# Eight scatters in flight, each on its own semaphore, in place of groups of four and sixteen

## Chip, core and metric

The kernel runs on one core of one Trainium2 chip. The metric is the device time in microseconds (us) of one execution. Before the change it is 3953.62 us, the median of three runs (3953.6 to 3955.76).

## The reference, cut to what matters

One layer of a transformer-like trunk over 1024 tokens of 1024 features: a mixing stage (attention heads beside a recurrent group), a cross-attention to 256 memory tokens, and a product-key expert layer ("PEER"), which is the last stage and the one that the change is in.

```python
q = (hn @ w_query).reshape(B, S, PEER_HEADS, 2, PEER_HALF)
s = jnp.einsum('bshpd,hpkd->bshpk', q, sub_keys)          # 2 x 128 scores for each head
v1, i1 = lax.top_k(s[..., 0, :], 16)
v2, i2 = lax.top_k(s[..., 1, :], 16)
cand = v1[..., :, None] + v2[..., None, :]
cv, ci = lax.top_k(cand.reshape(B, S, 8, 256), 16)
expert = e1 * 128 + e2                                    # one of 16384 experts
gate = jax.nn.softmax(cv, axis=-1)
...
pre = jnp.einsum('tkd,td->tk', expert_u[it], xt)          # 8 heads x 16 experts for each token
act = jax.nn.gelu(pre) * gt
out = jnp.einsum('tk,tkd->td', act, expert_v[it])
```

## The kernel before

All stages run one after another on one core. The last one, `peer_stage`, takes the time from about 1395 us to the end. It treats the eight tiles of 128 tokens in two ways.

**Dense tiles** (tiles 0 to 5, 768 tokens). TensorE computes the hidden values of all 16384 experts for them, 128 experts to a block, in 128 blocks (`block_in`, L2115, 48 matmuls of 384 columns a block). VectorE takes the low part of each block of weights first (`low_in`, L2409), so TensorE can be at most a block ahead of it. The hidden values go through Gelu on ScalarE and to `hidden_d` in HBM. Then comes the output product in two passes of 128 blocks, three tiles to a pass (`block_out`, L2206, 18 matmuls of 512 columns a block). Each block of a pass loads three things on SP's queue: the experts' output rows, the hidden values, and the gates from `gates_d` (`load_out`). VectorE multiplies hidden by gates (L2536) and splits both operands (L2544, L2548).

`gates_d` is a dense array of 16384 experts by 1024 tokens, zero at the start. The 16 chosen gates of each token and head are scattered into it by GpSimd (POOL): one indirect DMA for each k of the 16, 128 single elements each (L2095). A unit is one head of one tile; there are 48 dense units, so 768 scatters. The first five heads (`WRITTEN = 5`) write plainly, VectorE having added the gates of equal experts of the earlier heads; the last three add in the DMA (`ALU.add`). Units 0 to 23 are tiles 0 to 2 and must be in HBM before pass 0 loads its gates, units 24 to 47 are tiles 3 to 5 and must be there before pass 1: `load_out` waits for that at the first block of each pass (L1998). In units 0 to 14 and 24 to 38 POOL issues four scatters and waits until all have landed; in the others it issues 16 and waits.

**Looked-up tiles** (tiles 6 and 7, 256 tokens). Their 256 (token tile, head, k) slots are rows of experts fetched by POOL (`look_up`, L2078): one indirect DMA brings 128 rows of 8 KB, 1 MB in all, and VectorE does both products by itself: the hidden value (`row_hidden`, L2514) and the weighted sum (`row_sums`, L2529). VectorE's program fixes the block at which each pair of rows is used: `group_slot` places rows 0 to 147 at two rows for one and a half blocks of the first product, from its block 12 on; rows 148 to 175 at two rows for 8.5 blocks of pass 0, from its block 13; the other 80 at two rows for three blocks of pass 1. The rows lie in a ring of 8 buffers up to row 147, then in a ring of 6, and POOL waits for `row_used` before it writes a buffer again. Row 148 also waits for the last block of the first product.

POOL's queue carries both: the table `ROWS_BY` and `rows_by(i, k)` say how many rows are to be looked up by the time that unit i has issued its scatter k. In units 24 to 31 that is 4 rows for each unit, in units 15 to 23 it is 7, in units 32 and 33 none, from 34 to 46 about 2.

The chosen experts come from VectorE (`choose`, in pieces laid on fixed blocks by `unit_pieces`); `idx_ready` tells POOL that a unit's indices are there. A dense unit of heads 1 to 4 costs VectorE more than the others, as it also looks for experts that earlier heads chose (L2500, L2502).

## Time and profile before

| | |
|---|---|
| median of 3 runs | 3953.62 us |
| the profiled execution, device time | 3955.76 us |
| its span, first to last instruction | 3954.2 us |
| granted TensorE clock, mean | 0.967 |
| PE busy | 3657.3 us (92%) |
| VectorE busy | 2720.8 us (69%) |
| POOL busy | 1632.0 us (41%) |
| scatters (L2095) | 768, 1040.8 us busy, first at 1459.0, last at 3379.7 us |
| lookups (L2078) | 256, first at 1679.2 us |
| first product (L2115) | 1613.3 to 2804 us |
| output passes (L2206) | pass 0 from 2804 to about 3381 us, pass 1 to 3944 us |

The span is that of the slowest (here the only) core. A busy POOL in these lines is the time in which it writes the descriptors of an indirect DMA; the transfer itself is not in it.

### The profile page before, as it was taken

The page shows a single profiled execution, that of the slowest core. Times are in us where ns is not written, and L with a number is a line of the kernel's source. Part 1 is how long each engine was busy: PE and PEld are TensorE (multiplying, and loading weights), DVE is VectorE, ACT ScalarE, POOL GpSimd, SP SyncE. Part 2 cuts the span into 40 slices and gives each one's busy share as a digit, 9 for nine tenths or more (in the row PEclk, how much of TensorE's full clock was granted, in tenths as well). Part 3 has the DMA queues.
Part 4 walks back from the last instruction along what each step waited for, and adds up shares of the span by engine and source line. Part 5 has one row for each costly group of instructions (what it writes and reads, how often), then busy time and mean ns, then how long its engine had stood idle before and what let it go on. Part 6 is the DMA issues. An engine that isn't in the chain of part 4 may idle for free.

```text
span 3954.2 us, 55399 instructions
## 1 busy us (share of the span) xinstructions
PE 3657.3 (92%) x19324; PEld 3162.2 (80%) x19324; DVE 2720.8 (69%) x5322; ACT 1250.8 (32%) x1831; POOL 1632.0 (41%) x1352
## 2 busy tenths in 40 slices
PE   8989799998998999899999999877989999899999
PEld 6854498887876778899999999877877877678887
DVE  5443377774133268679988899776798666589997
ACT  3013344442122221333333333222344333333334
POOL 1023222231101115555668787655555777312220
PEclk9989899999999999999999999888999999899999
DMA  3259400002310143277788888555678989799997
GB/s 115 95 191 399 168 20 19 19 9 80 101 43 0 43 135 91 82 251 247 245 311 272 285 264 270 199 195 183 217 257 262 291 260 273 277 351 396 397 394 270
DMA packets 322465, 788.63 MB, mean 199 GB/s; under 512 B 83232, under 2 KB 191776, under 8 KB 288416
## 3 DMA queue, kind: packets, MB, share of 16 engines
q1 hardware_dynamic: 210208, 451.28, 33.4%
q0 software_dynamic: 112128, 336.01, 25.2%
q8 instruction: 35, 0.57, 0.1%
q14 instruction: 94, 0.77, 0.1%
HBM read 643.09 MB, written 144.05 MB: 199 GB/s over the span
## 4 chain that ended last, share of the span: by engine, by line
PE 23%; POOL 16%; issue 9%; DVE 8%; DMA 6%; DVEq 2%; ACT 1%; SPq 0%; POOLq 0%; ACTq 0%
POOL gates_d L2095 14%; PE peer_ps L2206 10%; PE peer_ps L2115 10%; DMA gates_d<-peer_gates,peer_idx 3%; PE peer_ps L2129 2%; DMA peer_gat<-gates_d 2%; DVE peer_acc L2529 1%; DVEq L2422 1%; DVE peer_ul L2409 1%; POOL late_rows L2078 1%; POOL rows L2078 1%; POOL peer_rows L2078 1%; DVE rows L2514 1%; DVE peer_rows L2514 0%; DMA peer_rows<-in_expert_uv,peer_idx 0%
## 5 line engine op out<-in xcount | busy, mean ns | idle before, releaser
L2095 POOL DMA_INDIRECT gates_d<-peer_gates,peer_idx x768 | 1040.8, 1355 | 462.6 <-issue 219.8
L2115 PE MATMUL peer_ps<-high,peer_uh 128*128 128x384 f32 x2048 | 532.3, 341 | 89.9 <-DVE peer_ul L2409 83.9
L2115 PE MATMUL peer_ps<-low,peer_uh 128*128 128x384 f32 x2048 | 527.1, 338 | 0.0
L2115 PE MATMUL peer_ps<-high,peer_ul 128*128 128x384 f32 x2048 | 526.6, 338 | 0.0
L2115 PEld LDWEIGHTS peer_ps<-high,peer_uh 128*128 128x128 f32 x2048 | 375.5, 192 | 98.6 <-issue 86.6
L2115 PEld LDWEIGHTS peer_ps<-low,peer_uh 128*128 128x128 f32 x2048 | 376.8, 191 | 0.0
L2115 PEld LDWEIGHTS peer_ps<-high,peer_ul 128*128 128x128 f32 x2048 | 376.2, 191 | 0.0
L2206 PE MATMUL peer_ps<-peer_vh,peer_ah 128*128 128x512 f32 x1026 | 321.7, 395 | 28.8 <-DVE peer_al L2548 27.1
L2078 POOL DMA_INDIRECT late_rows<-in_expert_uv,peer_idx x108 | 147.6, 1367 | 438.6 <-DVE peer_acc L2529 369.3
L2206 PE MATMUL peer_ps<-peer_vh,peer_al 128*128 128x512 f32 x1026 | 318.9, 392 | 0.0
L2206 PE MATMUL peer_ps<-peer_vl,peer_ah 128*128 128x512 f32 x1026 | 318.6, 392 | 0.0
L2206 PEld LDWEIGHTS peer_ps<-peer_vh,peer_ah 128*128 128x128 f32 x1026 | 191.5, 189 | 78.8 <-DVE peer_al L2548 38.1
L2206 PEld LDWEIGHTS peer_ps<-peer_vl,peer_ah 128*128 128x128 f32 x1026 | 194.4, 189 | 41.2
L2206 PEld LDWEIGHTS peer_ps<-peer_vh,peer_al 128*128 128x128 f32 x1026 | 194.1, 189 | 41.0
L2206 PE MATMUL peer_ps<-peer_uh,peer_ah 128*128 128x512 f32 x510 | 160.9, 397 | 27.7 <-DVE peer_al L2548 23.2
L2254 ACT ACTIVATE peer_uh<-peer_raw 128x1024 fp32r<-128x1024 f32 x96 | 101.5, 1058 | 250.7 <-PE peer_ps L2115 238.4
L2304 ACT ACTIVATE peer_ah<-peer_act_in 128x384 fp32r<-128x384 f32 x171 | 88.7, 519 | 235.8 <-DVE peer_act_in L2536 225.0
L2206 PE MATMUL peer_ps<-peer_uh,peer_al 128*128 128x512 f32 x510 | 160.5, 396 | 0.0
L2206 PE MATMUL peer_ps<-peer_ul,peer_ah 128*128 128x512 f32 x510 | 159.5, 394 | 0.0
L2409 DVE TENSOR_TENSOR peer_ul<-peer_raw,peer_uh 128x1024 fp32r<-128x1024 f32 x96 | 117.3, 1222 | 57.8 <-ACT peer_uh L2254 52.2
L2514 DVE CUSTOM_DVE_ANT_0 late_rows<-late_rows,peer_xrow 128x1024 f32<-128x1024 f32 x108 | 128.3, 1220 | 37.9 <-DMA late_rows<-in_expert_uv,peer_idx 37.9
L2254 ACT ACTIVATE peer_uh<-first_raw 128x1024 fp32r<-128x1024 f32 x48 | 50.8, 1059 | 311.7 <-PE peer_ps L2115 290.8
(474 smaller groups left out, 7674.0 us busy)
## 6 DMA issues: line engine op xcount, KB each, us to landing
peer_raw<-in_expert_uv SPq DMA_DIRECT2D x170, 512.0 KB
gates_d<-mla_zeros POOLq DMA_DIRECT2D x128, 512.0 KB
hidden_d<-peer_hid SPq DMA_DIRECT2D x128, 384.0 KB
peer_raw<-in_expert_u SPq DMA_DIRECT2D x86, 512.0 KB
first_raw<-in_expert_uv SPq DMA_DIRECT2D x86, 512.0 KB
peer_act_in<-hidden_d SPq DMA_DIRECT2D x171, 192.0 KB
peer_gat<-gates_d SPq DMA_DIRECT2D x171, 192.0 KB
first_raw<-in_expert_u SPq DMA_DIRECT2D x42, 512.0 KB
```

Source lines behind the costliest of these rows:

```text
L2078: pool.indirect_dma_start(buffer[:, :], None, expert_uv, bass.IndirectOffsetOnAxis(ap=idx[:, n, k:k + 1], axis=0)).then_inc(ready, 16)
L2095: pool.indirect_dma_start(gates_flat, bass.IndirectOffsetOnAxis(ap=idx[:, n, k:k + 1], axis=0), gates[:, n, k:k + 1], None, compute_op=ALU ...
L2115: last = nc.tensor.matmul(ps[i][:, a, 0:HD], w[:, cols], x[:, kc, a * HD:(a + 1) * HD], start=(kc == 0 and w is uh[i % 2] and x is high), ...
L2129: last = nc.tensor.matmul(ps[i][:, a, :], w[:, cols], x[:, kc, a * HALF:(a + 1) * HALF], start=(kc == 0 and w is uh[i] and x is high), sto ...
L2206: last = nc.tensor.matmul(ps[n % 4][:, a, :], x[:, i * P:(i + 1) * P], w[:, a * HALF:(a + 1) * HALF], start=(first_block and x is ah[r] an ...
L2254: nc.scalar.activation(uh[b % 2][:, :], raw[b % 3][:, :], ACT.Copy).then_inc(u_high, 1)
L2304: nc.scalar.activation(ah[q % RING][:, 0:n], act_in[q % 3][:, 0:n], ACT.Copy).then_inc(a_high, 1)
L2409: nc.vector.tensor_tensor(ul[b % 2][:, :], raw[b % 3][:, :], uh[b % 2][:, :].bitcast(F32), ALU.subtract).then_inc(u_low, 1)
L2422: dve.drain()
L2514: nc.vector.tensor_tensor_reduce(out=buffer[:, 0:D], in0=buffer[:, 0:D], in1=xrow[row_place(p)[0]][:, :], scale=1.0, scalar=0.0, op0=ALU.m ...
L2529: nc.vector.scalar_tensor_tensor(out=acc[tile][:, :], in0=rows(p)[0][:, D:2 * D], scalar=pre[:, p:p + 1], in1=acc[tile][:, :], op0=ALU.mul ...
```

## The change

The single semaphore `landed` becomes eight, one for each place in a ring (`ON_THE_WAY = 8`). A scatter with the running number s = 16i + k waits until scatter s - 8 has landed, and for nothing else but its indices. The waits for whole groups of four and of sixteen go. The lookups, which in units of the first five heads were issued right after such a group wait, now follow the scatter behind which `rows_by` puts them, in all units. The wait for `idx_ready` moves to the head of the unit, ahead of its lookups. The two waits of `load_out` and the last one of POOL go over the eight semaphores.

```diff
-TOGETHER = 4
+ON_THE_WAY = 8
...
-        landed = st.sem("landed")
+        landed = [st.sem(f"landed{i}") for i in range(ON_THE_WAY)]
...
                     scattered = sum(len(x) for x in PASSES[:p + 1]) * PH * TOPK
-                    sp.wait_ge(landed, 16 * scattered)
+                    for i in range(ON_THE_WAY):
+                        sp.wait_ge(landed[i], 16 * scattered // ON_THE_WAY)
...
             for i, n in enumerate(dense):
                 head, tile = units[n]
-                together = TOGETHER if head < WRITTEN else TOPK
+                pool.wait_ge(idx_ready, n + 1)
                 for k in range(TOPK):
-                    if k % together == 0 and i + k:
-                        pool.wait_ge(landed, 16 * (i * TOPK + k))
-                        for p in range(turn, rows_by(i, k)):
-                            look_up(p)
-                        turn = max(turn, rows_by(i, k))
-                    if k == 0:
-                        pool.wait_ge(idx_ready, n + 1)
+                    turns, place = divmod(i * TOPK + k, ON_THE_WAY)
+                    if turns:
+                        pool.wait_ge(landed[place], 16 * turns)
                     pool.indirect_dma_start(gates_flat, bass.IndirectOffsetOnAxis(ap=idx[:, n, k:k + 1], axis=0),
                                             gates[:, n, k:k + 1], None,
-                                            compute_op=ALU.bypass if head < WRITTEN else ALU.add).then_inc(landed, 16)
-                    if head >= WRITTEN:
-                        for p in range(turn, rows_by(i, k)):
-                            look_up(p)
-                        turn = max(turn, rows_by(i, k))
+                                            compute_op=ALU.bypass if head < WRITTEN else ALU.add
+                                            ).then_inc(landed[place], 16)
+                    for p in range(turn, rows_by(i, k)):
+                        look_up(p)
+                    turn = max(turn, rows_by(i, k))
             for p in range(turn, SLOTS):
                 look_up(p)
-            pool.wait_ge(landed, 16 * len(dense) * TOPK)
+            for i in range(ON_THE_WAY):
+                pool.wait_ge(landed[i], 16 * len(dense) * TOPK // ON_THE_WAY)
```

## Rows read from the trace of the kernel before

**Rows 1.** The page: the chain that ended last, by line.

```profile
POOL gates_d L2095 14%; PE peer_ps L2206 10%; PE peer_ps L2115 10%; DMA gates_d<-peer_gates,peer_idx 3%; PE peer_ps L2129 2%; DMA peer_gat<-gates_d 2%; DVE peer_acc L2529 1%; DVEq L2422 1%; DVE peer_ul L2409 1%; POOL late_rows L2078 1%; POOL rows L2078 1%; POOL peer_rows L2078 1%; DVE rows L2514 1%; DVE peer_rows L2514 0%; DMA peer_rows<-in_expert_uv,peer_idx 0%
```

**Rows 2.** Busy time by stretch, all engines: PE, PEld, DVE, ACT, POOL, clock, DMA share, GB/s.

```profile
1660.00:2450.00 790.00, 776.71 (x4460) 774.51 (x4459) 684.99 (x1676) 267.34 (x366) 551.42 (x389) 1.00 0.81 264
2450.00:2804.00 354.00, 283.23 (x1505) 278.51 (x1505) 248.73 (x596) 92.99 (x127) 210.74 (x192) 0.89 0.57 191
...
3050.00:3384.00 334.00, 322.21 (x1425) 265.51 (x1423) 204.84 (x287) 112.88 (x158) 254.72 (x151) 0.98 0.89 263
3384.00:3600.00 216.00, 195.00 (x833) 157.56 (x834) 170.42 (x239) 76.80 (x116) 38.87 (x32) 0.95 0.96 355
3600.00:3927.00 327.00, 327.00 (x1444) 270.71 (x1443) 302.65 (x427) 128.47 (x193) 69.08 (x47) 1.00 0.99 381
```

**Rows 3.** Waits of VectorE, 2450 to 2804 us.

```profile
DVE peer_rows L2514 <- DMA peer_rows<-in_expert_uv,peer_idx: 37.8, 9, 8.6
DVE rows L2514 <- DMA rows<-in_expert_uv,peer_idx: 37.3, 8, 8.0
```

**Rows 4.** Waits of POOL, 2450 to 2804 us, the two longest for a landing.

```profile
POOL rows L2078 <- DMA gates_d<-peer_gates,peer_idx: 40.2, 15, 3.5
POOL peer_rows L2078 <- DMA gates_d<-peer_gates,peer_idx: 39.5, 16, 3.9
```

**Rows 5.** POOL in order of time: first scatters of units 24 and 32, and one lookup.

```profile
2458.51 2.01 POOL L2095 DMA_INDIRECT gates_d<-peer_gates,peer_idx  x1 [1.65 <-DMA gates_d<-peer_gates,peer_idx]
...
2605.97 0.97 POOL L2078 DMA_INDIRECT rows<-in_expert_uv,peer_idx  x1 [3.19 <-DMA gates_d<-peer_gates,peer_idx]
...
2754.04 0.97 POOL L2095 DMA_INDIRECT gates_d<-peer_gates,peer_idx  x1 [0.30 <-issue]
```

**Rows 6.** Windows of L2095 alone: POOL busy (count), clock, DMA share, GB/s.

```profile
2458.00:2754.00 296.00, 137.01 (x128) 0.89 0.58 196
1700.00:1950.00 250.00, 107.29 (x92) 1.00 0.73 250
2050.00:2450.00 400.00, 244.80 (x138) 1.00 0.88 275
```

**Rows 7.** Windows of L2078 alone.

```profile
2458.00:2754.00 296.00, 37.86 (x32) 0.89 0.58 196
2050.00:2450.00 400.00, 80.73 (x61) 1.00 0.88 275
```

**Rows 8.** L2409, VectorE: its window over ten blocks, and the starts of blocks 80 and 125.

```profile
2179.40:2262.60 83.20, 12.26 (x10) 1.00 0.89 278
...
2312.60 1.22 DVE L2409 TENSOR_TENSOR peer_ul<-peer_raw,peer_uh 128x1024 fp32r<-128x1024 f32 x1
...
2780.85 1.22 DVE L2409 TENSOR_TENSOR peer_ul<-peer_raw,peer_uh 128x1024 fp32r<-128x1024 f32 x1 [5.16 <-ACT peer_uh L2254]
```

**Rows 9.** VectorE in order of time: the indices of unit 33 are written.

```profile
2475.76 0.18 DVE L2502 TENSOR_TENSOR peer_gates<-peer_gates,peer_e 128x16 f32<-128x16 f32 x1
```

**Rows 10.** A lookup on the chain, from issue to landing; row 52's wait on POOL.

```profile
2496.34 5.85 DMA peer_rows<-in_expert_uv,peer_idx
...
2036.77 1.42 POOL L2078 DMA_INDIRECT peer_rows<-in_expert_uv,peer_idx  x1 [1.08 <-DVE peer_acc L2529]
```

**Rows 11.** Waits of POOL, 2050 to 2450 us, for a landing.

```profile
POOL gates_d L2095 <- DMA gates_d<-peer_gates,peer_idx: 16.1, 7, 3.4
```

**Rows 12.** Waits of VectorE for rows, 1900 to 2000 us and 2804 to 3384 us.

```profile
DVE peer_rows L2514 <- DMA peer_rows<-in_expert_uv,peer_idx: 9.1, 2, 6.2
...
DVE late_rows L2514 <- DMA late_rows<-in_expert_uv,peer_idx: 37.9, 7, 9.7
```

**Rows 13.** Start of pass 1: PE's first product, VectorE's wait for gates, PE at speed again.

```profile
3390.89 1.22 PE L2206 MATMUL peer_ps<-peer_uh,peer_ah 128*128 128x512 f32 x2 [10.28 <-DVE peer_al L2548]
...
3388.06 0.56 DVE L2536 TENSOR_TENSOR peer_hid<-peer_hid 128x384 f32<-128x384 f32 x1 [21.27 <-DMA peer_hid<-gates_d]
...
3407.10 0.72 PE L2206 MATMUL peer_ps<-peer_uh,peer_ah 128*128 128x512 f32 x2
```

## The prediction

> **What bounds the kernel now.** I read the page's chain first [rows 1]. POOL's scatters hold 14% of it, as much as any matmul line, although POOL is busy for only 41% of the span. So somewhere TensorE waits for POOL. The windows say where [rows 2]: from 1660 to 2450 us PE is busy for 776.7 of 790 us, from 2450 to 2804 us for only 283.2 of 354 us, and pass 1 is short of full speed in its first 200 us and full afterwards.
>
> The window that loses most is read next. VectorE waits there 37.8 + 37.3 = 75.1 us for rows of experts [rows 3]. The rows come from POOL, and POOL waits in its turn, ahead of each lookup, for the last group of four scatters to land [rows 4]; the row of 2605.97 us shows one such wait, 3.19 us [rows 5]. POOL does not wait for its own inputs: the indices of unit 33 are written at 2475.8 us [rows 9], while POOL reaches unit 32 only at 2754.0 us [rows 5].
>
> The loss can be put in numbers. Eight units, 24 to 31, take 2458.5 to 2754.0 us, 36.9 us each [rows 5], and bring four rows each. VectorE's program wants four rows in three blocks. At full speed PE takes 83.2 us for ten blocks, so 25.0 us for three [rows 8]. POOL is 12 us too slow for each unit. That is why blocks 80 to 125 take 468.2 us [rows 8] and not 45 x 8.32 = 374.4, a loss of 93.9 us. Of it 75.1 us are waits for rows; the other 18.8 us are VectorE's own work, since the dense units of heads 3 and 4 fill more than three blocks.
>
> **What the change does to POOL.** In this stretch POOL's own work is 137.0 us for 128 scatters and 37.9 us for 32 lookups [rows 6, 7], with 0.30 us between two instructions [rows 5]. One unit then costs (137.0 + 37.9)/8 + 20 x 0.30 = 27.9 us, and the rest of the 36.9, 9.0 us, is waiting for landings. With eight on the way a scatter waits for one issued eight scatters earlier, at least 8 x 1.37 = 11 us before. A lookup, 1 MB on the same queue, has landed 5.85 us after its issue [rows 10], and the single waits in these rows are 3 to 4 us [rows 4], so this wait will mostly be over when POOL comes to it. I take the 9.0 us a unit as gone.
>
> The price after the change is bounded by two other windows. Where DMA is busier (share 0.73) a scatter takes 107.3/92 = 1.17 us [rows 6], and at a share of 0.88 a lookup takes 80.7/61 = 1.32 us [rows 7]. That gives 16 x 1.47 + 4 x 1.62 = 30.0 us a unit. The bounds are 27.9 and 30.0; VectorE's need, freed of row waits, is (468.2 - 75.1)/45 x 3 = 26.2 us. POOL is still slower than its consumer by 1.7 to 3.8 us a unit, 14 to 30 us over the eight.
>
> What covers this is the lead at unit 24. The ring of eight rows lets POOL be eight rows, six blocks or 50 us, ahead of the sums; less 5.85 us for the landing some 44 us. It was at that limit before unit 15 too: row 52 waited for VectorE [rows 10]. In units 15 to 23 the adding scatters cost 244.8/138 = 1.77 us, so a unit is 16 x 2.07 + 7 x 1.62 = 44.5 us [rows 6, 7], plus 16.1 us of landing waits over the 8.6 units in that window [rows 11], 1.9 us each. VectorE's need is seven rows, 43.7 us. The lead shrinks by at most 9 x 0.8 = 7 us to 37 after the change; before it shrank by 9 x 2.7 = 24 us. 37 covers 14 to 30, so I forecast no wait for rows at all in this product. Eight in flight in place of sixteen costs nothing here: eight adds are over 16 us of issue.
>
> **The sum.** (1) Waits for rows in 2450 to 2804: -75.1. The 18.8 us of VectorE's stay. (2) The same wait of 9.1 us at 1900 to 2000 us [rows 12]: units 12 to 14 were late by the same drains, and VectorE is full there, so -9. (3) Late rows in pass 0, 37.9 us of waits [rows 12]. Rows 148 on came late because POOL ran some 280 us behind the indices; now it comes to row 148 when the first product ends. From row 154 on the ring of six holds it to VectorE's pace, three pairs ahead. In the first 50 blocks of pass 0 VectorE still chooses experts beside the output work and should be the bound, so the one wait there, about 6 us, comes back in full. Later PE hides some, being fed from a ring of three blocks: it idles for 11.8 us of 334 in all [rows 2]. I take -6 and -10. (4) The start of pass 1. Its gates wait for all 768 scatters: VectorE waits 21.3 us, PE idles 10.3 and is at speed again only at 3407.1 us [rows 13]. That is 26.5 us from the end of its last product (3390.9 less 10.3), for two tiles' work, 12 products at 327/1444 = 0.23 us [rows 2] and 32 small ones, some 6 us; so 20 us are lost. Some remains, as the fourth tile's bank must be copied out first (L2555, 4.2 us of PE's wait): -15. (5) Eight lookups were issued back to back as the scatters ended. Six of them will now have been done in pass 0. PE is idle for 21 us of 3384 to 3600 at 355 GB/s, and not at all from 3600 on at a DMA share of 0.99 [rows 2]. Of the part that is not in (4), 0 to 18 us, I take -8.
>
> The sum is -123. Against the profiled execution's 3955.8 us that gives 3833 us; its own time is 2 us above the median of the runs, and I say 3832.
>
> Costed at nothing: seven more waits of SP at the head of each pass, and 768 waits already satisfied (lookups with satisfied waits show the same 0.30 us gap). The wait for row 148 now stands in unit 34, ahead of that unit's remaining scatters and of all later ones. What is behind it is needed only at pass 1. By the ring of six the last row before unit 47 is released near block 99 of pass 0, at 2720 + 99 x 4.4, or 3155 us; unit 47 takes 16 x 2.07 = 33 us, and pass 0 ends near 3381 - 100 = 3281: some 93 us of cover.
>
> **The rivals.** (a) The landing waits only shrink. Scatters and 1 MB lookups share one queue, and if a scatter behind two or three rows lands after 12 us or more, POOL waits again. At 33 to 35 us a unit it is 7 to 9 us short of VectorE, 56 to 72 less the lead of 37: 19 to 35 us of waits return, 3852 to 3868 us. Against it: waits of 3 to 4 us with only four in flight. (b) The transfers take it back. The Trainium skill, DMA: Bandwidth & Descriptors, section Issuing engines are not separate DMA queues, says that all DMAs share the same 16 engines, so quicker issue alone moves no bytes quicker. In the rows the stretch has room: share 0.57 at 191 GB/s [rows 2], and the pace it should reach is that of 2050 to 2450 us, 0.88 at 275 GB/s [rows 6], where PE lost almost nothing. In pass 1 the engines are full, and (5) and half of (3) may give nothing: -107 or less, about 3850 us. (c) No change: the pace is set by how fast the queue drains, and the wait moves from the group to the place. That would need 36.9/16 = 2.3 us for each scatter; in units 15 to 23 the same queue takes seven rows and 16 scatters in 46 us. 3954 us. (d) Slower: a lookup blocked on `row_used` now stands in front of scatters that pass 1 needs. It decides once the scatters end 93 us later than my estimate. Each 10 us beyond that cost 10, and it takes 120 more to eat the gain, 220 us in all: say 3965 us. The row ring would have to be released 25 blocks later than its program says. (e) More: POOL's lead is larger and pass 1 recovers fully, 3812 us.
>
> **Chances.** Forecast 0.60, its own range 3815 to 3850; (a) 0.18, (b) 0.10, (c) 0.03, (d) 0.03, (e) 0.06. The measurement can't tell less than 0.2%, 8 us, from no change. Faster 0.94, same 0.03, slower 0.03. The range takes in (b), (e) and most of (a): 3808 to 3875.
>
> **What would show it.** Units 24 to 31 at 26 to 30 us each, without groups of four; no wait of L2514 for rows between 2400 and 2720; the first product ending near 2720 with PE idle only by VectorE; late rows never waited for; POOL waiting for VectorE's sums (L2529) instead; scatters over well before pass 1, whose first gates come at once. Wrong would be: landing waits of POOL still tens of us, rows waited for at blocks 110 to 122, or a pass 1 that still loses its first 20 us.

## The result

The changed kernel takes 4123.1 us (median of four runs, 4107.5 to 4139.9); the kernel before takes 3953.6 us beside it (3951.9 to 3955.8). The ratio is 1.0429, with a 95% interval of 1.0387 to 1.0471: slower by 4%, where 3832 us and a gain of 3% were forecast. The range of 3808 to 3875 us does not hold it.

### The profile page after: what moved, and what is told of

It reads as the page before. It is cut to its first block, busy times and chain, and to the rows that moved or that the text cites. A ratio compares the mean times of both kernels' runs of the same rounds, so it can differ in the third digit from the quotient of the medians.

```text
span 4125.9 us, 55419 instructions
## 1 busy us (share of the span) xinstructions
PE 3726.8 (90%) x19324; PEld 3179.5 (77%) x19324; DVE 2721.9 (66%) x5322; ACT 1250.5 (30%) x1831; POOL 1618.7 (39%) x1352
## 4 chain that ended last, share of the span: by engine, by line
PE 42%; issue 8%; DMA 6%; DVE 6%; DVEq 2%; ACT 1%; another core or an unknown queue 1%; SPq 1%; ACTq 0%
PE peer_ps L2113 25%; PE peer_ps L2204 11%; PE peer_ps L2127 5%; DMA peer_hid<-gates_d 4%; DMA peer_gat<-gates_d 3%; DVEq L2420 1%; PE peer_ps L2150 1%; DVE peer_acc L2527 1%; DVE late_rows L2512 1%; DVE peer_act_in L2534 1%; ACT peer_uh L2300 0%; DVE peer_al L2546 0%; DVEq L2526 0%; SPq L1995 0%
## 5 line engine op out<-in xcount | busy, mean ns | idle before, releaser
L2113 PE MATMUL peer_ps<-high,peer_uh 128*128 128x384 f32 x2048 | 540.9, 343 | 44.6 <-issue 38.0
L2113 PE MATMUL peer_ps<-high,peer_ul 128*128 128x384 f32 x2048 | 538.9, 342 | 39.9 <-issue 39.7
L2113 PE MATMUL peer_ps<-low,peer_uh 128*128 128x384 f32 x2048 | 540.2, 343 | 34.4 <-issue 33.9
L2113 PEld LDWEIGHTS peer_ps<-high,peer_uh 128*128 128x128 f32 x2048 | 379.8, 193 | 58.7 <-issue 53.0
L2113 PEld LDWEIGHTS peer_ps<-high,peer_ul 128*128 128x128 f32 x2048 | 380.5, 193 | 50.3 <-issue 50.1
L2113 PEld LDWEIGHTS peer_ps<-low,peer_uh 128*128 128x128 f32 x2048 | 380.8, 193 | 48.0 <-issue 47.8
L2079 POOL DMA_INDIRECT late_rows<-in_expert_uv,peer_idx x108 | 142.1, 1315 | 626.1 <-DVE peer_acc L2527 510.1
L2204 PE MATMUL peer_ps<-peer_vh,peer_ah 128*128 128x512 f32 x1026 | 324.1, 397 | 36.9 <-DVE peer_al L2546 26.7
L2204 PE MATMUL peer_ps<-peer_vh,peer_al 128*128 128x512 f32 x1026 | 320.3, 393 | 6.1 <-issue 6.1
L2204 PE MATMUL peer_ps<-peer_vl,peer_ah 128*128 128x512 f32 x1026 | 319.7, 393 | 3.9 <-issue 3.7
L2204 PEld LDWEIGHTS peer_ps<-peer_vh,peer_ah 128*128 128x128 f32 x1026 | 190.5, 189 | 92.1 <-DVE peer_al L2546 43.4
L2204 PEld LDWEIGHTS peer_ps<-peer_vh,peer_al 128*128 128x128 f32 x1026 | 194.2, 189 | 49.1 <-issue 8.0
L2204 PEld LDWEIGHTS peer_ps<-peer_vl,peer_ah 128*128 128x128 f32 x1026 | 194.8, 190 | 47.1 <-issue 5.8
L2204 PE MATMUL peer_ps<-peer_uh,peer_ah 128*128 128x512 f32 x510 | 159.6, 394 | 9.7 <-DVE peer_al L2546 6.5
L2204 PE MATMUL peer_ps<-peer_ul,peer_ah 128*128 128x512 f32 x510 | 158.8, 392 | 6.6 <-issue 6.6
L2407 DVE TENSOR_TENSOR peer_ul<-first_raw,peer_uh 128x1024 fp32r<-128x1024 f32 x48 | 58.8, 1224 | 160.4 <-ACT peer_uh L2252 159.1
L2204 PE MATMUL peer_ps<-peer_uh,peer_al 128*128 128x512 f32 x510 | 158.6, 392 | 5.9 <-issue 5.9
L2079 POOL DMA_INDIRECT rows<-in_expert_uv,peer_idx x76 | 91.7, 1206 | 183.0 <-DVE peer_acc L2527 123.7
```

Of the source, the lines that this page charges most:

```text
L2079: pool.indirect_dma_start(buffer[:, :], None, expert_uv, bass.IndirectOffsetOnAxis(ap=idx[:, n, k:k + 1], axis=0)).then_inc(ready, 16)
L2113: last = nc.tensor.matmul(ps[i][:, a, 0:HD], w[:, cols], x[:, kc, a * HD:(a + 1) * HD], start=(kc == 0 and w is uh[i % 2] and x is high), ...
L2204: last = nc.tensor.matmul(ps[n % 4][:, a, :], x[:, i * P:(i + 1) * P], w[:, a * HALF:(a + 1) * HALF], start=(first_block and x is ah[r] an ...
L2407: nc.vector.tensor_tensor(ul[b % 2][:, :], raw[b % 3][:, :], uh[b % 2][:, :].bitcast(F32), ALU.subtract).then_inc(u_low, 1)
```

## The profile after

In the changed kernel the scatter is line 2092 (before 2095), the lookup 2079 (2078), the matmuls of the first, second and last part of the stage 2127 (2129), 2113 (2115) and 2204 (2206), those of the scores 2150, VectorE's row sums 2512 and 2527 (2514 and 2529). The page's chain, which stood at POOL's scatters in [rows 1], now runs through TensorE:

```profile
PE peer_ps L2113 25%; PE peer_ps L2204 11%; PE peer_ps L2127 5%; DMA peer_hid<-gates_d 4%; DMA peer_gat<-gates_d 3%; DVEq L2420 1%; PE peer_ps L2150 1%; DVE peer_acc L2527 1%; DVE late_rows L2512 1%; DVE peer_act_in L2534 1%; ACT peer_uh L2300 0%; DVE peer_al L2546 0%; DVEq L2526 0%; SPq L1995 0%
```

Stretches between fixed times, as in [rows 2], would compare different work here. So the stage is cut where TensorE passes from one part to the next: the head products, the expert blocks (L2113), the two output passes (L2204). Columns as in [rows 2]; first the kernel before:

```profile
1395.00:1613.00 218.00, 210.34 (x1030) 177.16 (x1031) 171.74 (x518) 48.13 (x68) 86.06 (x82) 0.98 0.36 112
1613.00:2804.00 1191.00, 1101.07 (x6210) 1092.44 (x6209) 956.73 (x2310) 378.47 (x512) 789.92 (x607) 0.96 0.72 235
2804.00:3945.00 1141.00, 1084.19 (x4708) 886.68 (x4706) 904.49 (x1520) 421.38 (x618) 497.17 (x336) 0.98 0.90 310
```

And the changed kernel:

```profile
1393.00:1700.00 307.00, 237.03 (x1031) 189.28 (x1032) 171.55 (x517) 46.78 (x67) 114.02 (x115) 0.83 0.26 78
1700.00:2961.00 1261.00, 1142.05 (x6208) 1104.01 (x6207) 957.16 (x2310) 378.64 (x512) 758.11 (x585) 0.93 0.67 222
2961.00:4117.00 1156.00, 1086.29 (x4709) 879.99 (x4708) 905.31 (x1521) 422.45 (x618) 487.20 (x324) 0.97 0.89 306
```

The same matmuls take 89, 70 and 15 us longer, 174 in all, against 4125.9 - 3954.2 = 171.7 us between the spans. TensorE's idle time grows from 154.4 to 258.6 us and its busy time by 69.8 us. Two things lengthen the busy time, and no run parts them: the granted clock falls to 0.83 and 0.93, and a matmul that comes alone has a longer row (0.48 us for one of 384 columns below, where 290 in a row take 50 us, 0.17 us each).

What ends TensorE's idle time is new (total, times, longest):

```profile
PE peer_ps L2113 <- issue: 111.6, 118, 2.3
PE peer_ps L2127 <- issue: 54.1, 39, 2.9
PE peer_ps L2204 <- issue: 35.1, 23, 2.2
...
PE peer_ps L2150 <- issue: 12.0, 8, 2.2
```

"Issue" is time for which the profile shows no wait at all: no data, no semaphore, no bank. There were 2 us of it in the kernel before, and there are 213 us now; 207 of them come as many gaps close together, with another within 5 us. The rest of its idle time is 46 us where it was some 152, so about 107 us of the old waits are gone (some of them perhaps only covered, since a TensorE without instructions waits for nobody). VectorE's waits for rows, 75.1 us in [rows 3], are not in the list at all, and POOL waits for its consumer in place of landings (510.1 us in the line below, 369.3 us in the kernel before):

```profile
POOL late_rows L2079 <- DVE peer_acc L2527: 510.1, 44, 42.4
```

The idle time has a place. POOL in order of time at the first scatters, and in the middle of a long run of them:

```profile
1457.12 1.07 POOL L2092 DMA_INDIRECT gates_d<-peer_gates,peer_idx  x1 [67.18 <-DVE peer_idx L2481]
...
2845.64 0.96 POOL L2092 DMA_INDIRECT gates_d<-peer_gates,peer_idx  x1 [0.31 <-issue]
2846.91 0.96 POOL L2092 DMA_INDIRECT gates_d<-peer_gates,peer_idx  x1 [0.30 <-issue]
```

TensorE inside that run and at its end; POOL's last scatter of it starts at 2873.5 us:

```profile
2845.57 0.48 PE L2113 MATMUL peer_ps<-low,peer_uh 128*128 128x384 f32 x1 [1.64 <-issue]
2848.36 0.48 PE L2113 MATMUL peer_ps<-high,peer_ul 128*128 128x384 f32 x1 [2.31 <-issue]
...
2879.16 1.39 PE L2113 MATMUL peer_ps<-high,peer_ul 128*128 128x384 f32 x2 [0.22 <-issue]
```

And 50 us of that run beside 50 us with adding scatters and lookups:

```profile
2828.00:2878.00 50.00, 10.54 (x23) 6.51 (x23) 0.00 (x0) 0.00 (x0) 35.47 (x37) 0.50 0.02 0
2200.00:2250.00 50.00, 50.00 (x290) 50.00 (x289) 44.64 (x109) 17.09 (x24) 42.38 (x26) 1.00 0.87 272
```

The reader is to see three things. POOL starts a plain scatter every 1.27 us without a break. TensorE does 23 matmuls where it does 290 elsewhere, and recovers within 6 us of the start of the last scatter. And almost nothing is being moved meanwhile: a DMA share of 0.02. VectorE and ScalarE do nothing in that window, for their next block of weights waits for TensorE's matmuls (L2251); so TensorE starves here without any work beside it but POOL's. The kernel before never shows this; its groups of four ended in a wait for the landing.

## The experiments

The first four runs ask what in a run of scatters does it: how fast they are issued (theory 1) or how many are on the way (theory 2).

**Two on the way.**

```diff
-ON_THE_WAY = 8
+ON_THE_WAY = 2
```

> The changed kernel with two scatters on the way in place of eight. A scatter of the kernel before is on the chip some 2.4 us from its start to its landing (its 0.96 us, then the 1.43 us for which POOL waits at the end of a group of four), and POOL starts one every 1.27 us, so two on the way hardly slow POOL. Theory 1 (the rate: plain scatters issued every 1.27 us without a break hold up the start of instructions on the other engines): 4080 to 4140 us, PE again idle some 200 us for 'issue' at its three product lines. Theory 2 (the depth: it takes more than two scatters queued): 3830 to 3960 us and under 30 us of such idle time.

Measured: 4146.4 us, ratio 1.0488 (1.0443 to 1.0533). The time is near what theory 1 said (6 us above its range), and its reason is not there: TensorE idles for 3 us for issue. In its place VectorE waits for rows:

```profile
DVE late_rows L2512 <- DMA late_rows<-in_expert_uv,peer_idx: 120.4, 13, 15.5
DVE rows L2512 <- DMA rows<-in_expert_uv,peer_idx: 95.0, 22, 8.6
DVE peer_rows L2512 <- DMA peer_rows<-in_expert_uv,peer_idx: 86.8, 20, 9.1
```

Two on the way slow POOL, against what the expectation held: its indirect transfers start 1.72 us apart over the first 32 and 2.1 to 2.2 us apart where lookups stand among them. So this kernel changed depth and pace together and tells them not apart; the two losses are near each other in size by chance.

**A pause behind every fourth plain scatter, and behind each.** In the second kernel the condition on `k` is left out and the count is 3.

```diff
                     pool.indirect_dma_start(...).then_inc(landed[place], 16)
+                    if head < WRITTEN and k % 4 == 3:
+                        for _ in range(6):
+                            nc.gpsimd.memset(spare[:, :], 0.0).then_inc(paused, 1)
+                            pauses += 1
+                            pool.wait_ge(paused, pauses)
```

> The changed kernel with a pause of about 1.4 us on POOL (six small memsets one after the other) behind every fourth plain scatter; eight may be on the way as in the changed kernel and no landing is waited for. Theory 1 (rate): the rhythm of the kernel before is back, so PE's issue idle time goes from some 210 us to under 30, and the time is 3830 to 3950 us. Theory 2 (depth, eight semaphores in place of a full drain): 4080 to 4140. A third, that the lookups among the scatters and not the scatters' rate are what slows PE, also says 4080 or more.

Measured: 3884.0 us, ratio 0.9825 (0.9784 to 0.9865); 1 us of TensorE's idle time is for issue. The change becomes a gain once the run of scatters is broken, and POOL waits for landings only 0.6 us in it. Theory 2 had 4080 us or more for it. What is left are rows that come late, 43.8 us of waits of VectorE between 2450 and 2804 us.

> The changed kernel with about 0.7 us of POOL work (three small memsets) behind every plain scatter, so that one starts every 2.0 us or so instead of every 1.27; no landing is waited for. Theory 1 (rate): issue idle time of PE under 30 us; POOL is later by 0.7 us a plain scatter, some 30 us over the plain scatters of a stretch of 50, so the time is 3850 to 3980 us. Theory 2 (depth): 4080 to 4140.

Measured: 4031.4 us, ratio 1.0197 (1.0152 to 1.0243). No idle time for issue, as theory 1 said, but the price of a slow POOL was put far too low: transfers start 2.12 us apart over 330 in a row, and VectorE waits 177 us for rows. 0.4 us more for each transfer than with the pause after four cost 147 us. The time lies above the range of theory 1, and theory 2 had 4080 us or more.

**Only the adding scatters roll.**

```diff
+                    if head < WRITTEN and k % 4 == 0:
+                        for at in range(ON_THE_WAY):
+                            pool.wait_ge(landed[at], 16 * ((i * TOPK + k - at + 7) // ON_THE_WAY))
-                    if turns:
+                    elif turns:
                         pool.wait_ge(landed[place], 16 * turns)
```

> Part of the change alone: scatters that add roll with eight on the way as in the changed kernel; the plain ones wait for all earlier ones ahead of every group of four, as in the kernel before, but lookups follow each scatter at once. Theory 1: no run of more than four plain scatters, so PE's issue idle time is under 20 us; the late rows of 2450 to 2804 us lose only part of their 75 us: 3880 to 3950 us. If the changed place of the lookups is what costs, and not the missing pauses: over 4000 us.

Measured: 3931.7 us, ratio 0.9926 (0.9899 to 0.9953), no idle time for issue, 109 us of waits for rows where the kernel before has 122. The new place of the lookups shows no cost, and the harm sits in the plain scatters.

**The cost by itself.** A kernel with endless loops on TensorE, VectorE and ScalarE and with phases of 32 transfers on POOL.

```diff
+                with pe.Fori(0, LOOPS) as g:
+                    for i in range(96):
+                        last = nc.tensor.matmul((ps0, ps1)[i % 2][:, 0:384], w[:, (i % 8) * P:(i % 8) * P + P],
+                                                v[:, 0:384], start=True, stop=True)
+                    last.then_inc(sem["mm"], 1)
```

> The disputed cost by itself; all of the reference's computation is left out. TensorE, VectorE and ScalarE run endless small loops (128x384 matmuls in groups of 96; 128x512 operations), and POOL goes through phases of 32 four-byte scatters each, some 130 us apart: without a break; drained after every four; with 1, 3, 5 or 7 small memsets behind each; with 3 or 6 memsets behind every four, 6 behind every eight or sixteen; adding ones; then 32 small gathers, 32 small direct transfers by POOL, 48 memsets, 12 row lookups, scatters of 16 partitions, scatters while SP streams loads, adding scatters with a row lookup behind each, and 32 small transfers by SP. Theory 1 as it stands after the paced runs (a break in which the queue runs empty is what counts, more than 1.2 us behind the end of a scatter): PE slows in the phases without a break, with 1 and 3 memsets and with four and 3; it runs full with the drain, with 5 and 7 memsets, with four and 6. Rival (average rate): the phases slow PE by their scatters per us, so four and 3 is worse than 3 behind each. Rival (POOL's own work on its port): the memsets slow VectorE and PE as well. If only scatters slow PE and neither gathers nor direct transfers do, it is writes of four bytes by an index list.

The phases that carry the reading, in this order: no break; drained after four; one memset behind each; three behind every fourth; six behind every eighth; six behind every sixteenth; adding; gathers; direct transfers by POOL; memsets; scatters of 16 partitions; scatters while SP streams. Columns as in [rows 2]:

```profile
95.00:138.00 43.00, 18.72 (x88) 15.94 (x86) 29.61 (x63) 33.85 (x54) 33.17 (x32) 0.70 0.02 0
195.00:247.00 52.00, 52.00 (x302) 52.00 (x301) 48.45 (x104) 49.52 (x79) 34.41 (x32) 1.00 0.01 1
261.00:311.00 50.00, 50.00 (x290) 50.00 (x289) 46.66 (x98) 47.61 (x76) 40.68 (x64) 1.00 0.01 0
...
664.00:716.00 52.00, 52.00 (x302) 52.00 (x301) 48.45 (x104) 49.52 (x79) 41.70 (x54) 1.00 0.01 0
782.00:833.00 51.00, 50.98 (x293) 50.47 (x293) 47.55 (x101) 48.58 (x77) 40.48 (x51) 1.00 0.01 0
836.00:882.00 46.00, 28.86 (x142) 26.85 (x142) 42.88 (x90) 43.81 (x70) 35.56 (x41) 0.84 0.02 1
884.00:952.00 68.00, 68.00 (x385) 68.00 (x384) 63.54 (x130) 64.75 (x103) 57.71 (x32) 0.98 0.19 0
953.00:998.00 45.00, 18.67 (x88) 15.98 (x86) 28.49 (x61) 33.33 (x53) 33.40 (x34) 0.68 0.02 0
998.00:1016.00 18.00, 17.09 (x87) 17.36 (x88) 16.33 (x34) 16.88 (x27) 16.34 (x31) 0.85 0.05 1
1051.00:1108.00 57.00, 57.00 (x331) 57.00 (x330) 55.30 (x51) 54.29 (x86) 53.64 (x48) 1.00 0.00 0
...
1185.00:1228.00 43.00, 16.01 (x72) 13.45 (x71) 24.52 (x55) 30.90 (x50) 29.07 (x32) 0.65 0.01 0
1287.00:1332.00 45.00, 17.97 (x84) 15.45 (x83) 27.53 (x59) 33.45 (x54) 33.25 (x32) 0.69 1.03 408
```

The loss of the real kernel is there, on three engines. It does not begin at once on all: in the first phase the first scatter starts at 95.3 us, TensorE's first gap stands 13 us behind it, VectorE's 27 us and ScalarE's 29 us. One memset behind each scatter takes it away, which theory 1 with its long break had called too short. It is not the bytes, for gathers and scatters of 16 partitions do the same and full streams beside them change nothing. It is not the rolling window either, for the gathers have none: all count on one semaphore. It is not POOL being busy: 48 memsets leave TensorE full (VectorE does 51 operations in 57 us beside them where it does 104 in 52). Direct transfers by POOL do not do it either: TensorE, slow from the gathers, recovers while they are issued. Adding scatters keep POOL for 1.8 us each and start 2.11 us apart; they are harmless, as the pace would have it. TensorE, VectorE and ScalarE in order of time inside the first phase, weight loads (PEld) shown too:

```profile
118.34 0.29 PEld L101 LDWEIGHTS ps<-v,w 128*128 128x128 f32 x1 [1.85 <-issue]
119.73 0.48 PE L101 MATMUL ps<-v,w 128*128 128x384 f32 x1 [1.64 <-issue]
121.16 0.29 PEld L101 LDWEIGHTS ps<-v,w 128*128 128x128 f32 x1 [2.53 <-issue]
...
122.56 0.48 PE L101 MATMUL ps<-v,w 128*128 128x384 f32 x1 [2.34 <-issue]
122.60 0.44 DVE L92 TENSOR_SCALAR by_dve<-x 128x512 f32<-128x512 f32 x1 [0.83 <-issue]
...
124.71 0.63 ACT L82 ACTIVATE by_act<-x 128x512 f32<-128x512 f32 x1 [0.79 <-issue]
```

TensorE gets one instruction, a weight load or a matmul, every 1.4 us (118.34, 119.73, 121.16, 122.56), and VectorE's next operation and ScalarE's come 1.4 us later too, at 123.99 and 126.11 us. So an engine gets its instructions too slowly. Are they held up on their way from memory? The trace has rows for that: it lists the packets that bring instructions as queues of their own. The kernel before has these,

```profile
q8 instruction: 35, 0.57, 0.1%
q14 instruction: 94, 0.77, 0.1%
```

and the kernel with the loops has, from 50 to 190 us, around its whole first phase, this one queue and no other:

```profile
q0 software_dynamic: 1024, 0.02, 0.5%
```

Those are the 32 scatters. As far as the trace lists them, no instructions are brought in that stretch, before, during or after the loss: the engines go round in their loops and still starve. So it is not a transfer of instructions that the scatters hold up here, and what they do hold up stays open.

Two cures were now at hand, a break that lets others through and a slower pace, and the next three kernels were built on the first.

> Again the cost by itself (all of the reference's computation left out), 32 plain scatters to a phase. Theory 1 after the first such kernel: TensorE, VectorE and ScalarE get instructions only slowly once POOL has issued about ten indirect transfers with nothing between them but the 0.30 us of its own issue; one 0.15 us memset that POOL waits for resets this. So: without a break PE slows; one memset behind every four or eight: full; behind every twelve or sixteen: PE loses a little at the end of each run; a memset behind each that is not waited for: full if only POOL's occupation counts, slow if it is the wait that lets the others through; 12 row lookups on the way at once: full as their run is short; plain scatters with a lookup behind every second one: slow; the same with a memset behind every fourth: full. With a TensorE loop of 8 matmuls in place of 96 PE slows as much if a loop is fetched anew each turn, and not at all if it is kept. With 128x512 matmuls of plain fp32 (several times as long each) PE loses little or nothing, since it needs fewer instructions. Rival (it is the transfers and not POOL's issue that slow the others): the memset that is not waited for changes nothing, and the long matmuls lose as much in percent.

Phases: no break; one memset behind each that is not waited for; one waited for behind every fourth, eighth and sixteenth; no break beside a TensorE loop of 8 matmuls, and beside long fp32 matmuls (VectorE and ScalarE had ended by then):

```profile
95.00:142.00 47.00, 31.16 (x116) 23.54 (x114) 43.83 (x93) 44.75 (x72) 36.34 (x32) 0.69 0.02 0
225.00:270.00 45.00, 22.14 (x91) 17.62 (x89) 34.55 (x75) 42.42 (x68) 42.59 (x64) 0.66 0.02 1
358.00:405.00 47.00, 31.55 (x133) 24.54 (x131) 43.83 (x93) 44.75 (x72) 36.75 (x40) 0.76 0.02 0
485.00:530.00 45.00, 24.02 (x104) 19.70 (x102) 37.71 (x79) 42.84 (x69) 35.10 (x36) 0.69 0.02 1
...
731.00:779.00 48.00, 41.53 (x188) 34.00 (x186) 44.72 (x96) 45.72 (x73) 37.69 (x34) 0.86 0.02 0
...
1277.00:1322.00 45.00, 28.15 (x124) 22.68 (x123) 33.87 (x72) 42.84 (x69) 34.90 (x32) 0.77 0.02 1
1468.00:1509.00 41.00, 38.36 (x89) 16.75 (x89) 0.00 (x0) 0.00 (x0) 30.70 (x32) 1.00 0.02 0
```

Against the expectation, the short break resets nothing, whatever its place. The mean distance of the starts (from the first to the last, over their number less one) orders the long phases of both kernels: at 1.22 to 1.37 us TensorE is busy for 0.35 to 0.44 of the phase (1.36 and 1.37 are those with lookups between the scatters; a memset behind every fourth did not help them), at 1.40 to 1.41 us for 0.49 to 0.63, at 1.44 for 0.66, at 1.47 for 0.83 to 0.87, and at 1.56, 1.60, 1.63, 1.64 us and above for all of it. The 12 lookups at 1.29 us end about when the loss begins and cost 3 of 16 us. The short TensorE loop suffers like the long one.

One caution goes with that order: in these phases the mean distance is measured and not set. One scatter takes 0.96, 1.04 or 1.21 us of POOL while VectorE works beside it, and only 0.96 in the last phase, where VectorE has ended; and the phase without a break, the same program in both kernels, has 1.34 us and 0.43 of TensorE's time in the first, 1.44 us and 0.66 in the second. A starved VectorE may thus quicken POOL as much as a quick POOL starves the others. But one phase shows the pace at work inside it. Behind its memset at 754.2 us the phase with one behind sixteen has a scatter every 1.52 us from 756.1 to 777.4 us, and TensorE works without a gap again while they go on:

```profile
756.61 0.48 PE L88 MATMUL ps<-v,w 128*128 128x384 f32 x1 [0.77 <-issue]
757.35 32.86 PE L88 MATMUL ps<-v,w 128*128 128x384 f32 x145 [0.26 <-issue]
```

The long matmuls lose 3 of 41 us at 1.26 us. They are not spared, only hit later, 37 us after the first scatter at 1468.4 us:

```profile
1506.52 0.59 PE L98 MATMUL ps<-x 128*128 128x512 f32 x1 [0.75 <-issue]
```

By then 86 of them have started, against 56 to 74 of the shorter ones ahead of the first gap in the phases without a break of the first kernel, and 62 to 65 in the first three such runs of the changed kernel (91 in the one from 2801.8 us, 16 us after its start). So the count of instructions decides more than the time: it looks as if each engine lived on a stock that is filled too slowly. That is a reading of these counts and not shown, and VectorE and ScalarE, silent in the last phase, may have a part in it.

**Short breaks in the real kernel.** One small memset, waited for, once four or eight indirect transfers have been issued since the last.

```diff
+                    row += 1 + max(0, rows_by(i, k) - turn)
                     turn = max(turn, rows_by(i, k))
+                    if head < WRITTEN and row >= 4:
+                        row = 0
+                        pauses += 1
+                        nc.gpsimd.memset(spare[:, :], 0.0).then_inc(paused, 1)
+                        pool.wait_ge(paused, pauses)
```

> The changed kernel with one small memset (0.2 us, waited for) on POOL once four indirect transfers, scatters or lookups, have been issued since the last such break, among the plain scatters only. Theory 1: no PE idle time for issue (under 5 us), and POOL is some 1.5 us earlier per four scatters than with the six memsets of the run before, so that less than 20 us of waiting for rows is left in 2450 to 2804 us in place of 44: 3850 to 3880 us. Rival (the break must outlast a transfer, so that nothing is on the way): over 4000 us.

> The same with the small memset only once eight indirect transfers have been issued since the last. Theory 1 (about ten in a row, some 12 us, are what the other engines can bear): 3845 to 3880 us, within 0.3% of the break after four. If the bound is nearer eight in a full kernel, where lookups of 1 MB stand among the scatters: PE idle 20 to 80 us for issue and 3890 to 3960 us.

Measured: 4032.5 us, ratio 1.0222 (1.0188 to 1.0255), and 4054.8 us, 1.0248 (1.0223 to 1.0274). Theory 1 missed by over 100 us in both, and the break after four met the number of its rival, that a break must outlast a transfer; the next three runs decide against that. In the profiled executions, of 3991.6 and 4089.7 us, TensorE idles for 125 and 175 us for issue, and no row is late. The first 32 scatters go at 1.33 and 1.31 us each (before 1.81, changed kernel 1.29), as one memset hardly stops POOL; the scatter below started 2.00 us after the one before it, which itself had taken 1.55 us:

```profile
1472.00 0.96 POOL L2094 DMA_INDIRECT gates_d<-peer_gates,peer_idx  x1 [0.28 <-POOL peer_spare L2105]
```

**The pace.** The same edit with three memsets, or two, once four have been issued, or six once eight have; and the kernel before with a larger group.

```diff
                     if head < WRITTEN and row >= 4:
                         row = 0
-                        pauses += 1
-                        nc.gpsimd.memset(spare[:, :], 0.0).then_inc(paused, 1)
-                        pool.wait_ge(paused, pauses)
+                        for _ in range(3):
+                            pauses += 1
+                            nc.gpsimd.memset(spare[:, :], 0.0).then_inc(paused, 1)
+                            pool.wait_ge(paused, pauses)
```

```diff
-TOGETHER = 4
+TOGETHER = 8
```

> The changed kernel with three small memsets (about 1.2 us to the next transfer) once four indirect transfers have been issued since the last break, among the plain scatters. Theory 1b, formed after the short breaks failed (what counts is the mean pace: one indirect transfer per 1.3 to 1.4 us slows the other engines after some 12 us, one per 1.5 us or more does not): the pace is about one per 1.5 us, so PE loses under 10 us to issue, and POOL is less late than with six memsets: 3850 to 3885 us. Rival (a break must be as long as a transfer's landing, some 1.4 us behind its issue): PE idle over 60 us and 3950 us or more.

> The changed kernel with six small memsets (about 1.8 us) once eight indirect transfers have been issued since the last break. Theory 1b (mean pace): the pace is that of three memsets after four, so the same time, 3850 to 3890 us, and PE loses under 10 us to issue. Rival (the length of a run counts: more than four or so without a break): PE idle over 40 us for issue and over 3900 us.

> The changed kernel with two small memsets (about 0.8 us) once four indirect transfers have been issued since the last break. Theory 1b: the pace is near one per 1.4 us, at the bound between the one small memset that left 113 us of PE idle time for issue and three: PE idle 20 to 80 us for issue, 3880 to 3980 us, between the runs with one and with three.

> The kernel before with plain scatters drained after every eight in place of every four, lookups where they stand in it. Theory 1b (mean pace): 8 x 1.27 us and a drain of 1.4 us make one per 1.4 us, near the bound: PE idle 10 to 60 us for issue where before has none; POOL earlier by some 0.14 us a scatter, 15 us over 2450 to 2804: 3920 to 3990 us in all. If the rolling window itself (own semaphores) is what slows PE and not the pace: no idle time for issue and 3900 to 3945 us.

Measured, with the mean distance of transfers in the first long run of POOL and TensorE's idle time for issue:

| kernel | us | ratio (95% interval) | distance, us | issue, us | waits for rows, us |
|---|---|---|---|---|---|
| three after four | 3857.8 | 0.9743 (0.9718 to 0.9767) | 1.57 | 7 | 26 |
| six after eight | 3868.8 | 0.9770 (0.9724 to 0.9817) | 1.58 | 4 | 26 |
| two after four | 3873.4 | 0.9814 (0.9767 to 0.9861) | 1.53 | 0 | 24 |
| before, groups of eight | 3887.2 | 0.9836 (0.9804 to 0.9869) | 1.53 | 18 | 26 |

The column "issue" needs a second look. The 7 us of the first row are one gap, and the kernel before has the same one, there put down to VectorE. The line of this run, then that of the kernel before:

```profile
1609.77 3.78 PE L2159 MATMUL peer_ps<-peer_keys,peer_q 128*128 128x128 f32 x16 [6.61 <-issue]
1609.88 3.78 PE L2152 MATMUL peer_ps<-peer_keys,peer_q 128*128 128x128 f32 x16 [6.38 <-DVE peer_q L2416]
```

The 18 us of the last row are of this kind too, but for some 3 us: they are single gaps of up to 3.1 us, most of them within 0.2 us of the end of an operation of VectorE or ScalarE, and TensorE goes on without a gap behind them. Only at 1848 and at 2714 us do a few short ones come together as in the changed kernel. So none of the four starves TensorE for more than about 3 us, and the run with groups of eight does not show the loss in a kernel without a rolling window, as was expected of it.

The pace is what counts. Four and eight in a row at one pace do the same, and the pauses may be shorter than a landing. Nor is it the number on the way at once: eight scatters at 1.27 us last 10 us, and one is on the way for some 2.4 us (0.96 us and the 1.43 us of a wait at the end of a group of four), so a row of eight has as many on the way as a long run, by this estimate. Two memsets after four, and the groups of eight, were expected at the bound; they lie on its good side, and their times below the ranges, which began at 3880 and 3920 us. The first of the four beats both kernels, the one before by 2.6%. Its three parts, cut as above:

```profile
1395.00:1613.00 218.00, 210.45 (x1031) 177.23 (x1032) 171.97 (x517) 48.02 (x68) 115.06 (x172) 0.98 0.37 112
1613.00:2746.00 1133.00, 1092.21 (x6209) 1085.55 (x6209) 955.81 (x2310) 379.00 (x512) 826.75 (x857) 0.98 0.75 247
2746.00:3853.00 1107.00, 1075.42 (x4708) 876.74 (x4706) 904.51 (x1520) 422.02 (x618) 514.00 (x399) 0.99 0.93 319
```

## Why the prediction was wrong

The step that failed is a term that the sum put at nothing without a reason, and that is not even in "Costed at nothing": what a faster POOL does to the other engines. The forecast took POOL's work to concern POOL alone, so that issuing plain scatters faster could only help. In the kernel before plain scatters come in groups of four with a landing wait between, 1.8 us from one transfer to the next on average. The forecast took the drains away and priced a unit of 20 transfers at 27.9 to 30.0 us, one every 1.40 to 1.50 us. That alone is a pace at which the loops lose between 13 and 51% of TensorE's time (1.40 to 1.47 us above), and the long runs of scatters without lookups then went at 1.27 us, a pace that the kernel before holds only for a few transfers at a time. It bounded what this would do to POOL but not what it would do to the others. It costs 213 us of TensorE's time without instructions, and some 70 us more of busy time. None of the five rivals had it; the one on the other side, (d), placed its loss in a blocked lookup at pass 1, and that was never met.

The other steps, one by one:

- Landing waits of POOL gone and the forecast waits for rows of (1) and (2), 75.1 and 9.1 us: right in mechanism. The changed kernel has no wait for rows at all. The price of a unit was right too: units 24, 26 and 28 take 29.1, 28.8 and 28.1 us in the changed kernel, where 27.9 to 30.0 were forecast; the others of 24 to 31 take 34.6 to 38.0 us, as POOL then waits for the consumer that starves. With the pace held at 1.57 us 26 us of the waits return in the stretch of (1) and none in that of (2), and the expert blocks are 58 us shorter (1191 to 1133) where -84 were forecast.
- (3), late rows in pass 0, and (4), the start of pass 1: right. The 37.9 us of waits in [rows 12] are gone in the changed kernel and in the one with three memsets. POOL waits 510.1 us for VectorE's sums instead, as forecast (369.3 before). The last scatter starts at 3494.6 us, VectorE waits 2.7 us for the first gates of pass 1 at 3551 us, and TensorE, which idled for 10.28 us in [rows 13], does not idle there.
- (3) to (5) gave -39 as a sum for pass 0 and 1 (-6, -10, -15, -8). With the pace held the two passes are 34 us shorter (1141 to 1107).
- The rivals (a) and (b), landing waits or bandwidth giving part back, were not seen: POOL's landing waits stay away, and the two stretches run at 0.75 and 0.93 of the DMA engines where before it was 0.72 and 0.90.

So of the 123 us of the sum up to 107 were saved in the changed kernel, under a loss of 213 + 70 us; with POOL held back 92 us are left as a gain by the spans (2550 less 2458), a size that the sum overstated by a third: 26 of the 31 us that are missing are in the expert blocks, where 26 us of waits for rows came back.

## What to carry to other kernels

A wait that is removed from one engine may have been pacing another: before a stall is priced as pure gain, look whether any row shows the engine at the pace that it will then reach, and treat a pace outside the rows as an unknown with a bound on both sides. Here POOL's plain scatters and lookups starve TensorE when they start 1.41 us apart or less on average over some tens of them, and at 1.52 us or more no run shows a loss of more than 3 us by it; a short pause after every four of them, 1.57 us on average, costs less than either a drain after four or none. And read idle time for "issue" with POOL's row of the same moment beside it: a run whose time nearly agreed with a theory (two on the way) had lost it elsewhere. A single gap put down to "issue" proves little, as the one of 6.61 us shows; many close together do.

## What the runs showed of the hardware

- Indirect transfers issued by POOL back to back slow the start of instructions on TensorE, VectorE and ScalarE. In the kernel with the loops the first gap comes on TensorE 13 us after the first transfer, on VectorE 27 us and on ScalarE 29 us; each then gets one instruction in 1.4 us. In the changed kernel TensorE is back at speed within 6 us of the start of the last one. By mean distance of their starts the loss is 57% of TensorE's time at 1.34 us, its first 13 us at full speed included, 15% at 1.47 and nothing from 1.56 us on in the kernel by itself, and nothing in one stretch of 20 us at 1.52 us; in the full kernel 1.53 us cost 0 and about 3 us.
- It is the same for scatters and gathers, for 128 and 16 partitions, at a DMA share of 0.02 and of 1.03; it is absent for POOL's memsets and, in 17 us of them, for its direct transfers at 0.54 us each.
- An adding scatter of four bytes on 128 partitions keeps POOL for 1.81 us, a plain one for 0.96 to 1.21 us, in the last phase of the second kernel with loops, with VectorE silent, always for 0.95 to 0.97 us.
- The Trainium skill, Runtime: NRT & Kernel Launch, section Instruction fetch mechanics, has each sequencer fetch its stream by a DMA queue of its own, in blocks of 256 instructions, while it runs the block before, so that the cost is mostly hidden. The traces show such packets (in the kernel before 35 of 16 KB on q8 and 94 of 8 KB on q14), and they are not what is held up: from 50 to 190 us the kernel with the loops moves none, and TensorE still loses 57% of the first phase. Which part of POOL's work does it, and on what way to the other engines, stays open. Every execution listed here has a recorded span and clock, so it is not shown either that the recording has no part in it.
